# A hybrid decoder step on one core: sample projection ahead of its state updates, 128-column keys, repacked branch work

### What does this kernel compute?

```python
m = sigmoid(gate_a) * (ya @ w_branch_a) + sigmoid(gate_b) * (yb @ w_branch_b)
x = x + m @ w_out
h = rms_norm(x, g_norm_ffn)
q = (h @ w_q).reshape(rows, 8, 2, 64)
s = einsum('thcd,hcnd->thcn', q, sub_keys)            # 128 keys a half
sv, si = top_k(s, 16)
cand = sv[:, :, 0, :, None] + sv[:, :, 1, None, :]    # 256 sums a head
fv, fpos = top_k(cand, 16)
wts = softmax(fv)
act = gelu(einsum('thkd,td->thk', u[eidx], h))
x = x + einsum('thk,thkd->td', wts * act, v[eidx])
# sample rows also update a matrix state of 8 sequences x 4 heads:
state = state * decay + einsum('bjhd,bjhe->bhde', k_end, v)
```

### What does the change do?

The sample's output projection, norm and query projection come before its two state updates on TensorE, and the updates fill in later. The query weights in the slot that `osq` and `vblk1` occupied are loaded when `o1` is filled. Keys are kept turned once (`keysT`, 128 columns), and the two halves of the scores are two groups of matmuls over 64 lanes each, the second behind the first; the block of zeros around the keys and its clearing are gone, and the wait for the stored states stands in front of the copy of the scores on ScalarE. The row scale of tile A goes into the exponential instead of into the copy of scores. Branch, output and query pieces stand at other gathers. Slots 4 to 7 are used from gather 32 on. The high parts of the rows are copied on ScalarE.

```diff
-    jobs += [("cza", "v"), ("czb", "v"), ("us0.0", "v"), ("us0.1", "v"), ("o0", "v"), ("mTq", "v"), ("us1.0", "v"),
-             ("us1.1", "v"), ("o1", "v"), ("woC", "v"), ("sqC", "a"), ("ybT0", "v"), ("ybT1", "v"), ("hTC", "v"), ("gr4", "a"), ("pqC", "a"), ("pqTC", "a"),
-             ("kk0", "v"), ("kk1", "v"), ("gr5", "a"), ("psC", "a")]
-    jobs += [(f"gr{m}", "a") for m in SECOND_GATES[2:7]] + [("list0", "x"), (f"gr{SECOND_GATES[7]}", "a"),
-                                                           ("za0", "v"), ("zb0", "v")]
+    jobs += [("cza", "v"), ("czb", "v"), ("o0", "v"), ("mTq", "a"), ("o1", "v"), ("woC", "v"), ("us0.0", "v"),
+             ("us0.1", "v"), ("sqC", "a"), ("ybT0", "v"), ("ybT1", "v"), ("hTC", "v"), (f"gr{SECOND_GATES[0]}", "a"),
+             ("us1.0", "v"), ("us1.1", "v"), ("kk0", "v"), ("kk1", "v"), ("pqC", "a"), ("pqTC", "a"), ("psC", "a")]
+    jobs += [(f"gr{m}", "a") for m in SECOND_GATES[1:6]] + [("list0", "x")]
+    jobs += [(f"gr{m}", "a") for m in SECOND_GATES[6:8]]
...
-MORE_AT = WIDER + 4
...
-    return q % 4 if q < WIDER else q % NS
+    return q % 4 if q < WIDER else (q + 4) % NS
...
-ROUTE_FROM = (24, 31)
+ROUTE_FROM = (20, 31)
...
+QUARTER_AT = (14, 16, 17, 18)
+NORM_AT, HIGH_AT, LOW_AT = (24, 56), (25, 66), (27, 74)
...
-MERGES = [f"z{_s}{_m}" for _s in "ab" for _m in range(1, KT)]
+MERGES = [f"z{_s}{_m}" for _s in "ab" for _m in range(KT)]
+MERGE_AT = (-1, -1, 0, 1, 2, 3, 3, 4, 5, 6, 7, 7, 8, 9, 10, 11)
 for _i, _z in enumerate(MERGES):
-    WORK += [(_z, "v", _i - 1, _i + 1, 5 + _i % 3)]
-for _i, _b in enumerate((7, 5, 6, 7)):
-    WORK += [(f"wA{_i}", "v", 14 + 2 * _i, min(16 + 2 * _i, 21), _b)]
-WORK += [("tA0", "a", 17, 18, 2), ("tA1", "a", 19, 20, 2), ("tA2", "a", 20, 21, 5), ("tA3", "a", 21, 21, 2),
-         ("pq1", "a", 22, 22, 3), ("ps1", "a", 23, 23, 6), ("la1", "v", 27, 27, 2), ("lb1", "v", 36, 36, 5)]
-for _i, _b in enumerate((5, 7, 6, 5)):
-    WORK += [(f"wB{_i}", "v", 25 + 2 * _i, 27 + 2 * _i, _b)]
+    WORK += [(_z, "v", MERGE_AT[_i], MERGE_AT[_i] + (1 if _z == "zb7" else 2), (5, 6, 7, 2)[_i % 4])]
+WORK += [("wA0", "v", 12, 13, 5), ("wA1", "v", 14, 15, 6), ("wA2", "v", 15, 16, 7), ("wA3", "v", 17, 17, 5),
+         ("tA0", "a", 14, 15, 2), ("tA1", "a", 16, 17, 2), ("tA2", "a", 16, 17, 6), ("tA3", "a", 17, 17, 2),
+         ("pq1", "a", 18, 18, 3), ("ps1", "a", 18, 18, 7), ("la1", "v", 23, 23, 2), ("lb1", "v", 36, 36, 5)]
+for _i, (_q, _b) in enumerate(((20, 5), (22, 7), (25, 6), (27, 5))):
+    WORK += [(f"wB{_i}", "v", _q, _q + (1 if _i == 1 else 2), _b)]
...
-        (vblk1,), _ = place(h_at + 4096, ("vblk1", [SAMP, DEC_B, BV]))
-        vblks = (vblk, vblk1)
+        vblks = (vblk[0:SAMP], vblk[64:64 + SAMP])
...
-                elif last == "o1":
-
-                    need(sp, "o1")
                 elif last:
                     sp.wait_ge(filled, AT[last] + 1)
...
-            pool.wait_ge(mixer_out, 16 * N_MIX_OUT)
-            pool.memset(kbd[:, :, :], 0.0).then_inc(zeroed, 1)
...
-                    pool.wait_ge(filled, AT["gr2"] + 1)
+                    pool.wait_ge(filled, AT["woC"] + 1)
                 if q == 2:
                     pool.wait_ge(filled, AT["gr3"] + 1)
-                if q == MORE_AT:
+                if q == WIDER:
                     pool.wait_ge(work_filled, WORK_AT["wB3"] + 1)
...
-                if q == 28:
-                    pool.wait_ge(rows_normed, 4)
-                    high_rows(A)
...
-            sample_update(0)
             read_states(A)
             bank = open_("mTq")
...
-            sample_update(1)
             read_states(B)
             need(pe, "mTq")
             quarters_of("wo", "woC", mTc)
+            sample_update(0)
...
             second_gate(SECOND_GATES[0])
+            sample_update(1)
+            pe.wait_ge(keys_landed, 16)
+            for i in range(2):
+                bank = open_(f"kk{i}").rearrange("p (h n) -> p h n", h=4)
+                for h in range(4):
+                    ins = pe.transpose(bank[:, h, :], keys[:, 4 * i + h, :], ident)
+                close(ins)
             need(pe, "hTC")
             quarters_of("wq", "pqC", htc)
...
-            second_gate(SECOND_GATES[1])
             bank = open_("psC")
             need(pe, "pqTC")
-            pe.wait_ge(kbd_ready, 1)
-            for b in range(2):
-                for c in range(4):
-                    ins = pe.matmul(bank[32 * c:32 * c + 32, 256 * b:256 * b + 256], qpc[:, b, 32 * c:32 * c + 32],
-                                    kbd[:, 2 * c + b, :], start=True, stop=True)
+            pe.wait_ge(keys_turned, 1)
+            for half in range(2):
+                lanes = slice(64 * half, 64 * half + 64)
+                if half:
+                    pe.wait_ge(half_scored, 1)
+                for b in range(2):
+                    c0 = 256 * b + PK * half
+                    for c in range(4):
+                        ins = pe.matmul(bank[32 * c:32 * c + 32, c0:c0 + PK], qpc[lanes, b, 32 * c:32 * c + 32],
+                                        keysT[lanes, 2 * c + b, :], start=True, stop=True)
+                if half == 0:
+                    ins.then_inc(half_scored, 1)
...
             close(spread_lists(open_("list0"), 0))
-            second_gate(SECOND_GATES[7])
-            close(branch(open_("za0")[:, 0:AB], "wa", 0, yaT))
-            close(branch(open_("zb0")[:, 0:AB], "wb", 0, ybT))
+            for mt in SECOND_GATES[6:8]:
+                second_gate(mt)
...
-            keep_second(SECOND_GATES[1])
+            act.wait_ge(mixer_out, 16 * N_MIX_OUT)
             copy(sc[:, 0].rearrange("r h n -> r (h n)"), drains("psC"), "psC")
...
-                act.activation(rt[:, 2 + w:3 + w], rt[:, 2 + w:3 + w], ACT.Exp).then_inc(w_exp, 1)
+                act.wait_ge(scale_ready, 1)
+                act.activation(rt[:, 2 + w:3 + w], rt[:, 2 + w:3 + w], ACT.Exp, scale=stat[:, A, 3:4]
+                               ).then_inc(w_exp, 1)
+
+            def high_rows(t):
+
+                act.wait_ge(rows_normed, 4 + t)
+                if t == B:
+                    act.wait_ge(work_filled, WORK_AT["wB3"] + 1)
+                for half in range(2):
+                    act.activation(hl[t][:, half, :], h2[:, t, :], ACT.Copy).then_inc(h2_high, 1)
...
-                    if TILE_OF[n] == A:
-                        act.wait_ge(scale_ready, 1)
-                        work_release(act.activation(out, bank, ACT.Copy, scale=stat[:, A, 3:4]), job)
-                    else:
-                        work_release(act.activation(out, bank, ACT.Copy), job)
+                    work_release(act.activation(out, bank, ACT.Copy), job)
```

More of the change, by code:

```diff
@@ L242, in pieces_of @@
     if job == "pq1":
-        return 19, 21, 22, 22
+        return 15, 17, 18, 18
+    if job in ("wA0", "wA2"):
+        return last, last
     return (last - 1, last) if job[0] == "w" else (last,)
@@ L303, in hybrid_step @@
             ("atm", [P, 2, BH, P]))
-        (osq,), _ = place(h_at, ("osq", [P, 2 * BH, BV]))
         (ropet,), _ = place(h_at - 1280, ("ropet", [P, 10, 2 * ROPE]))
@@ L309, in hybrid_step @@
             ("ybq", [P, BV]), ("s0", [P, 2, DEC_B, BV]), ("st", [P, 5, 2, BV]), ("vb", [P, 3, 512]),
-            ("ke", [P, 3, 2, P]), ("vblk", [SAMP, DEC_B, BV]), ("eb", [P, 2, NT]), ("oss", [P, 3, 4, BH]),
+            ("ke", [P, 3, 2, P]), ("vblk", [P, DEC_B, BV]), ("eb", [P, 2, NT]), ("oss", [P, 3, 4, BH]),
             ("spent", [P, 2, NT]), ("lrT", [RANK, NT]), ("wgu", [RANK, 256]))
@@ L330, in hybrid_step @@
         (sgb,), _ = place(marks["gate"], ("sgb", [P, KT, AB]))
-        (kbd, sc), at = place(marks["s0"], ("kbd", [P, PH, 2 * PK]), ("sc", [P, 2, 2, 2 * PK]))
-        assert at <= marks["vb"]
+        (sc,), at = place(marks["s0"], ("sc", [P, 2, 2, 2 * PK]))
+        assert at <= marks["st"]
+        (keysT,), at = place(marks["st"], ("keysT", [P, PH, PK]))
+        assert at <= marks["st"] + 4096
         (hlc, hiq, loq, qpc, pqc), at = place(
@@ L345, in hybrid_step @@
         assert at <= marks["gate"], (at, marks["gate"])
-        (htc, h2q), _ = place(marks["eb"] - 1024, ("htc", [P, KT, SAMP]), ("h2q", [P, 256]))
+        (htc,), _ = place(marks["mq"], ("htc", [P, KT, SAMP]))
+        (h2q,), _ = place(marks["eb"], ("h2q", [P, 256]))
         tslots = [nc.alloc_sbuf_tensor_at(f"tslot{i}", [P, 4096], F32, offset=t) for i, t in enumerate(t_at)]
@@ L406, in hybrid_step @@
         e8_ready = sem("e8_ready")
-        kbd_ready = sem("kbd_ready")
+        keys_turned = sem("keys_turned")
         fv_ready, w_exp, routed = sem("fv_ready"), sem("w_exp"), sem("routed")
@@ L417, in hybrid_step @@
         quarter_ssq, scale_ready = sem("quarter_ssq"), sem("scale_ready")
+        half_scored = sem("half_scored")
         N_SMALL_IN, N_CACHE_IN, N_MIX_OUT = 2, 4, 8
@@ L580, in _ @@
                 src = vb[0:SAMP, C, m * BV:m * BV + BV].unsqueeze(1).broadcast_to([SAMP, DEC_B, BV])
```

(100 more changed lines are left out.)

### What did one profiled run look like?

How to read it: one execution, slowest core, us unless ns; L and a number is a source line. 1 busy time by engine, 2 the same in 40 slices (tenths; PEclk the granted TensorE clock), 3 DMA queues, 4 the chain that set the end, 5 groups by cost and what they waited for, 6 DMA issues and landing times.

```text
span 996.4 us, 13694 instructions
## 1 busy us (share of the span) xinstructions
PE 744.0 (75%) x4568; PEld 376.8 (38%) x4568; DVE 593.8 (60%) x1473; ACT 377.0 (38%) x1166; POOL 302.2 (30%) x322
## 2 busy tenths in 40 slices
PE   6999989799887887676677786576566666666664
PEld 5777776476554543332332332122111111111121
DVE  2132454264555888999798889855445554544453
ACT  2140532232234353544844434435333333333343
POOL 3100010212322243344243434343333333333330
PEclk9999999999998988797676857555555555555555
DMA  9922239536997799999999999999999999999993
GB/s 321 306 101 92 79 110 307 198 127 234 399 371 288 258 403 427 425 426 426 426 421 426 426 427 425 426 425 426 424 427 427 427 426 427 426 427 427 426 425 133
DMA packets 67611, 347.44 MB, mean 349 GB/s; under 512 B 8867, under 2 KB 14086, under 8 KB 30662
## 3 DMA queue, kind: packets, MB, share of 16 engines
q0 software_dynamic: 42352, 306.16, 74.2%
q1 hardware_dynamic: 25190, 40.42, 12.1%
HBM read 344.03 MB, written 3.54 MB: 349 GB/s over the span
## 4 chain that ended last, share of the span: by engine, by line
DMA 39%; PE 29%; DVE 14%; issue 10%; ACT 6%; POOL 1%; DVEq 0%; SPq 0%; POOLq 0%; ACTq 0%
DMA uv<-in_peer_uv,idx 38%; PE ps L671 9%; DVE uv L1976 5%; PE ps L1085 5%; PE ps L1097 2%; PE ps L1015 2%; PE ps L762 1%; PE ps L663 1%; ACT acts L1381 1%; ACT wz L1384 1%; DMA ring<-in_w_peer_q 1%; ACT acts L1373 1%; PE ps L781 1%; ACT h L1423 1%; PE ps L1062 1%
## 5 line engine op out<-in xcount | busy, mean ns | idle before, releaser
L1976 DVE CUSTOM_DVE_ANT_0 uv<-ps,uv 128x1024 f32<-128x1024 f32 x288 | 350.9, 1221 | 204.7 <-DMA uv<-in_peer_uv,idx 198.0
L1085 PE MATMUL ps<-uv,wz 128*32 128x256 f32 x2304 | 269.5, 554 | 208.6 <-ACT wz L1384 208.2
L625 POOL DMA_INDIRECT uv<-in_peer_uv,idx x288 | 273.8, 951 | 481.5 <-PE ps L1085 422.7
L1373 ACT ACTIVATE acts<-dots 128x1 f32<-128x1 f32 x288 | 58.2, 202 | 394.6 <-DVE dots L1976 391.6
L1085 PEld LDWEIGHTS ps<-uv,wz 128*32 128x32 f32 x2304 | 53.7, 129 | 390.6 <-ACT wz L1384 377.1
L671 PE MATMUL ps<-hT,ring 128*128 128x256 f32 (+2 forms) x512 | 123.2, 399 | 0.0
L671 PEld LDWEIGHTS ps<-hT,ring 128*128 128x128 f32 x512 | 96.0, 190 | 22.7 <-issue 1.2
L1384 ACT ACTIVATE wz<-cst,acts 128x32 f32<-128x32 f32 x288 | 92.5, 321 | 9.4
L1381 ACT ACTIVATE acts<-acts,wT 128x1 f32<-128x1 f32 x288 | 84.9, 295 | 9.4
L1062 PE MATMUL ps<-hla,e 128*128 128x512 f32 x160 | 75.5, 561 | 10.3 <-DVE dots L1976 10.3
L1062 PE MATMUL ps<-hlb,e 128*128 128x512 f32 x128 | 76.0, 693 | 0.0
(11 more groups left out here) (341 smaller groups left out, 748.2 us busy)
## 6 DMA issues: line engine op xcount, KB each, us to landing
ring<-in_w_in SPq DMA_DIRECT2D x8, 2048.0 KB, 8.7
uv<-in_peer_uv,idx POOLq DMA_INDIRECT x288, 15.2
ring<-in_w_out SPq DMA_DIRECT2D x2, 2048.0 KB, 8.7
tslot<-in_w_out SPq DMA_DIRECT2D x2, 2048.0 KB, 20.1
tslot<-in_w_branch_a SPq DMA_DIRECT2D x2, 1024.0 KB, 10.6
tslot<-in_w_branch_b SPq DMA_DIRECT2D x1, 2048.0 KB, 17.4
tslot<-in_w_peer_q SPq DMA_DIRECT2D x1, 2048.0 KB, 7.8
ring<-in_w_peer_q SPq DMA_DIRECT2D x1, 2048.0 KB, 12.0
```

Of the source, the lines that this page charges most:

```text
L625: pool.indirect_dma_start(uv[s][:, :], None, peer_uv, bass.IndirectOffsetOnAxis(ap=idx[:, u, at:at + 1], axis=0)).then_inc(uv_landed[s], 16)
L1085: ins = pe.matmul(ps[32 * c:32 * c + 32, bank, c0:c0 + 256], wz[q % NS], uv[s][:, D + 256 * c:D + 256 * c + 256], start=opens, stop=True, ...
L1373: act.activation(acts[:, 0, s:s + 1], dots[:, s:s + 1], ACT.Gelu).then_inc(gelu_done, 1)
L1976: dve.tensor_tensor_reduce(u, rows, u, 1.0, 0.0, ALU.mult, ALU.add, dots[:, s:s + 1]).then_inc(dotted, 1)
```

### How long did it take before?

| | before |
|---|---|
| device time, median of 3 runs | 1000.71 us (999.12 to 1002.04) |
| profiled execution, own time | 998.38 us |
| its span | 996.4 us |
| PE / DVE / ACT / POOL busy | 744.0 / 593.8 / 377.0 / 302.2 us |
| all gathers | 306.16 MB, 74.2% of 16 DMA engines' span |
| first gather begins to issue | 231.4 us |
| last gather begins to issue | 969.0 us |
| HBM, mean over the span | 349 GB/s |
| chain that ended last, by engine | DMA 39%, PE 29%, DVE 14%, issue 10%, ACT 6% |

### Did it help?

Run time went down by 1.2%.

| | before | after |
|---|---|---|
| device time, median | 1000.61 us (999.12 to 1002.04) | 989.18 us (988.67 to 990.15) |
| profiled execution, own time | 998.38 us | 989.00 us |
| profiled execution, its span | 996.4 us | 987.1 us |
| copy of the sample's scores begins | 210.46 us | 198.98 us |
| gather 0 begins to issue | 231.36 us | 219.91 us |

The ratio is 0.9881, with a 95% interval of 0.9863 to 0.9900: faster by 11.4 us. The two profiled executions are 9.4 us apart in time and 9.3 us in span, because the one of before lies 2.2 us under its median; sums over the traces are to be held against 9.3 us. Gathers are counted from 0 here, as in the code. The three rows of before shown as gathers 18, 32 and 36 are the 18th, 32nd and 36th, numbers 17, 31 and 35 in this count; the intervals between them that the prediction used do not change by that.

The account below looks back on a forecast made before the run. The prediction took DMA at 426 GB/s to bound the kernel from about gather 36, so the start and unused line before count: 9 - 1 + 12 = 20 us off 1000.7, given as 980.5 us, range 969 to 991 us.

Parts of the forecast that it names:

- the first of its two gains: Ahead of gather 0: scores' copy, routing, list and gather 0 come some 9 us earlier, less perhaps 1 us for two gates.
- The second gain: Gathers 18 to 36: earlier routing, smaller scores and four fresh slots win back about half of 23.6 us unused, 12 us.
- the copy of the sample's scores 9 us earlier: Chain before gather 0: query weights land about 7 us earlier, a 3.46 us gate moves behind the scores; copy some 9 us earlier.
- two gates between the list and gather 2: Between list and gather 2: two gates now stand there, perhaps 1 us lost.
- the 1.5 us set aside for the stored states: At the scores' copy: it now waits for the stored states, whose updates come later; a loss of about 1.5 us.
- 23.6 us there as unused: Gathers 18 to 36: 54.2 and 13.6 us where 18 gathers need 44.2; unused in TensorE's pieces and A's first routing latency.
- the line as full from gather 0 to 18: Gathers 0 to 18: the DMA line was taken as already full in the kernel before; no gain was counted there.
- nothing can be seen: From about gather 36 to the end: DMA-bound at 426 GB/s, 2.46 us a gather, other engines have room; the change shows nothing.

### Why the time came out 8.7 us above the forecast

The forecast was 980.5 us, in a range of 969 to 991 us, and 989.18 us was measured, near the upper edge. (The forecast's own sum, 20 us off 1000.7 us, is 980.7 us.) The direction held, and the first of its two gains, 8 us by an earlier start of the gathers, came out larger. The second gain, 12 us out of the stretch in which the line was not full, did not come, and that is the step that failed; that the time still fell into the range is owed in part to the first gain, which was priced too low.

**The start of the gathers: forecast 8 us, measured more.** The forecast had the copy of the sample's scores 9 us earlier, less 1 us for two gates between the list and gather 2. The copy came 11.5 us earlier (210.46 to 198.98 us) and so did gather 0 (231.36 to 219.91 us). Two terms were missed. The matmuls of the sample's queries, which followed an idle wait of 11.97 us for weights, took 5.50 us, and take 3.64 us where no wait precedes them: in the 5 us from 195 us the granted clock was 0.54 before and 1.00 after, so TensorE began them near its level of 1.2 GHz instead of at 2.4 GHz. And the 1.5 us set aside for the stored states did not arise: the scores' copy began 0.08 us behind the matmuls. Putting the two state updates back ahead of the projection brought the wait (11.72 us) and the slow matmuls (5.02 us) back, moved gather 0 by 5.9 us, and gave 999.31 us: 10.1 us more by the medians, nearly all of the gain. The two gates between the list and gather 2 did cost more than said: gather 2 came 5.28 us behind gather 1, where it had been 1.84 us, so that it was 8.0 us earlier than before; at gather 4 the lead was 10.3 us again.

**Gathers 18 to 36: forecast 12 us, measured 1 to 2 in the use of the line.** The forecast took 23.6 us there as unused, and half of them as winnable by an earlier first routing of tile A, smaller scores and four fresh slots at gather 32. It also took the line as full from gather 0 to 18. The busy time by stretch of the kernel before shows otherwise:

```profile
231.40:281.60 50.20, 42.32 (x255) 27.83 (x253) 25.99 (x51) 13.13 (x44) 16.13 (x17) 1.00 0.96 376
281.60:335.80 54.20, 42.21 (x253) 27.19 (x254) 31.44 (x79) 21.90 (x66) 15.46 (x16) 0.87 0.81 302
335.80:349.40 13.60, 13.15 (x72) 8.69 (x72) 11.29 (x29) 4.10 (x15) 3.77 (x4) 0.89 0.77 254
```

The line moved 376 GB/s in the first 50.2 us, not 426. In the other two stretches it moved 16.4 and 3.5 MB, 46.5 us at 426 GB/s, so 21.3 of 67.8 us were lost; and its engines were busy 0.81 and 0.77 of the time, so they stood idle for only about 14 us of it (an estimate from the shares, against 1.01 when full). The routing did come earlier: the list that gather 32 waits for was being copied at 311.49 us, 24 us before its old time of 335.64 us. But gather 32 issued at 327.74 us, 0.94 us behind the end of tile B's last output piece at 326.80 us, for which the change makes it wait. That TensorE's total of work set this pace is read from its load and was not tested: no run took a piece away. From gather 0 to gather 36 it is busy 99.6 of 119.9 us before and 97.4 of 112.8 us after, as the busy time by stretch shows, first before and then after:

```profile
231.40:351.30 119.90, 99.58 (x593) 64.85 (x591) 70.51 (x161) 39.87 (x128) 36.31 (x39) 0.93 0.87 329
```

```profile
219.90:332.70 112.80, 97.38 (x594) 65.39 (x592) 62.24 (x141) 39.35 (x122) 34.42 (x36) 0.97 0.87 327
```

The line moves 329 GB/s in the one and 327 in the other. So of the 7.1 us by which the stretch is shorter, (119.9 x 0.329 - 112.8 x 0.327) MB / 0.426 = 6.0 us are bytes that are issued but not yet moved, and 1.1 us are a gain: four fresh slots at gather 32 let the issue run ahead, which is backlog and not time. The bytes moved up to 430 us say nearly the same: 277 against 264 GB/s on the mean, a lead of 13.1 us, of which 11.45 us are the earlier gather 0. The scores in 128 columns are no saving either: the sample's took 1.05 us in one piece and take 0.68 and 0.69 us in two, at full clock both times. And the packed pieces moved a hole: the last output piece of A, its turn, the queries and the scores wait for each other behind two gathers, and gather 23 came only 1.8 us earlier than before, where gather 0 came 11.45 us earlier, while two holes of before, 6.25 and 7.34 us between gathers, shrank to 2.64 and 4.81 us. With these pieces, the slots and the high rows put back at their old gathers the kernel took 993.50 us, so all that together is worth 4.3 us by time, a third of what was forecast, with intervals that overlap.

**Behind gather 36: forecast that nothing can be seen, which was wrong.** 8 pieces of ScalarE work that the change does not touch, 4 copies of 0.41 us each behind every gather from 80 to 87, slow the release of the slots to one in about 3.4 us. The median time from a gather's issue to its landing, a measure of the backlog, was 13.8 us before from 430 to 460 us and still 12.2 us from 460 to 495 us, and the line gave 424 to 428 GB/s. After, it was 10.7 us and then 7.3 us, and the line ran dry: 333, 333 and 372 GB/s in three stretches of 10 us, 5.6 us of the line. With the copies spread over four times as many gathers the dip vanishes and the span falls from 987.1 to 984.1 us; by time, 989.18 to 987.18 us, which is not clear of the spread, and the same edit in the kernel before is worth 1.1 us, which its interval does not tell from nothing. Why there was less backlog is not settled. With the 1.89 us copy of tile B's high rows, which the change moved to ScalarE, back on GpSimd, the median was 12.4 us and the dip lost 3.9 us instead of 5.6, yet the time stayed at 989.29 us. With the pieces, slots and both high rows as before, the median was 12.6 us and the dip still lost 4.3 us up to 510 us, where the full change loses 6.0 us. So neither that copy nor the packing is the whole of it; the scores in two groups and TensorE's clock (0.62 from 430 to 470 us, 0.83 before) were not tested.

**The main cause of the outcome** is the earlier start of the gathers, 11.45 us at gather 0, which the line keeps until 430 us. The state updates' place behind the sample's projection gives 5.9 us of it in one execution and 6.6 us in another, and with the updates put back ahead of it alone the kernel took 999.31 us instead of 989.18. In the spans of the two profiled executions the sum comes within about 1 us: 11.45 us at gather 0 and 1 to 2 us until the stream is full, less 3.0 us for the dip, against 9.3 us measured; by the medians the kernels are 11.4 us apart. The parts by time do not add up to that: the updates' place is worth 10.1 us and the placing of the pieces 4.3 us, each measured with the rest of the change in the kernel, so the two are not independent. With the old placing, 12.3 us at gather 0 were 7.0 us at gather 32. There, and in the change, two merges and a gate stand among the gathers that stood ahead of them; that these cost it is argued, not shown.

What stays open: the dip lost 5.6 us of the mean over the DMA engines, but only 3.0 us of span came back without it. The last gather landed at 975.56 us although the mean over the engines had fallen to 133 GB/s in the 5 us from 970 us, so the engines do not end together, and a hole in the mean need not be one in the slowest. Nothing was run to show that. The Trainium skill, in DMA: Bandwidth & Descriptors, section Why a DMA increments its semaphore by 16 and not by 1, says that a transfer issued by GpSimd counts as landed only when all 16 engines have reported; the two numbers agree with it. Open too is why the kernel with the updates ahead needed 5 us more in most executions than in its first profiled one. In the one of 998.61 us, gather 0 came 0.7 us later than in that one and the dip lost 7.9 us instead of 6.5 between 460 and 510 us; why the dip varies was not found.

### What carries over to other kernels?

When a stream of transfers through a ring of slots bounds the time, read three things apart: when it starts, whether another engine's total work sets the pace until it is full, and how much backlog it has where some engine is briefly slower. Latency taken out of a chain wins little where another engine is busy for most of the stretch anyway (here TensorE, 97.4 of 112.8 us), and a slow stretch that a backlog hid in one kernel can show in the next one, where the backlog is smaller. Before a wait for weights is filled with other work, count also the slower clock of the matmuls behind it.

### What did the runs show of the hardware?

- After an idle wait of 11.97 us (11.72 us with the updates ahead), the same 64 matmuls took 5.50 us (5.02 us); without the wait 3.64 us. The granted clock in the 5 us from 195 us was 0.54 with the wait and 1.00 without it.
- The line gave 425 or 426 GB/s over 460 us of gathers of 1.05 MB in every kernel. The Trainium skill, in HBM Reference, section Specifications (TRN2), gives about 425 GB/s for a core that streams alone, bounded by its 16 DMA engines; the trace agrees.
- The issue of the two stores of the updated states by SyncE took 4.90 us before, and 1.01 us after, where they followed the weights' transfer instead of standing among it; with the updates ahead, among it again, it took 6.24 us.
